# Gate logits of a matrix memory summed by a small product, and four value turns placed before a projection chunk

**Profiler page.** One profiled execution on the slowest core, in us unless ns is written; L12 is line 12 of the kernel. 1 busy time (PEld: TensorE's weight loads), 2 busy tenths in 40 slices (PEclk: granted clock), 3 DMA queues, 4 the chain that ended last, 5 costly groups with the idle time before them and its releaser, 6 DMA issues.

```text
span 2085.9 us, 25753 instructions
## 1 busy us (share of the span) xinstructions
PE 1991.9 (95%) x9672; PEld 1601.7 (77%) x9672; DVE 1135.1 (54%) x1717; ACT 781.2 (37%) x1328; POOL 401.5 (19%) x334
## 2 busy tenths in 40 slices
PE   7997899999999999999999999988898999999996
PEld 6885588888887788888889877766566788888885
DVE  6557457667666665454554354565524655344443
ACT  6435442322325222222332355556645442222222
POOL 3000009999300595000000000042001000000000
PEclk9998899999999999999999999999999999999998
DMA  5320036666431564332264433323215423333231
GB/s 154 91 68 21 24 97 213 202 203 200 141 98 58 174 197 139 101 96 86 80 158 111 121 112 107 106 76 116 62 60 169 144 78 89 96 101 101 88 93 50
DMA packets 275143, 233.60 MB, mean 112 GB/s; under 512 B 16679, under 2 KB 248482, under 8 KB 274520
## 3 DMA queue, kind: packets, MB, share of 16 engines
q1 hardware_dynamic: 255216, 164.19, 27.2%
q0 software_dynamic: 18224, 62.91, 9.6%
q10 hardware_dynamic: 1624, 5.45, 1.1%
HBM read 215.41 MB, written 12.58 MB: 109 GB/s over the span
## 4 chain that ended last, share of the span: by engine, by line
PE 86%; DVE 7%; ACT 4%; issue 1%; DMA 0%; POOL 0%; ACTq 0%; SPq 0%; DVEq 0%
PE bank L1049 26%; PE bank L1051 25%; PE bank L1050 25%; DVE wlo L1684 1%; PE bank L1598 1%; PE bank L1216 1%; ACT arena L730 1%; PE bank L1616 1%; PE bank L1323 1%; ACT whi L514 1%; PE bank L1474 1%; PE bank L1593 1%; PE bank L1101 1%; PE bank L1482 1%; ACT arena L894 1%
## 5 line engine op out<-in xcount | busy, mean ns | idle before, releaser
L1049 PE MATMUL bank<-xhi,whi 128*128 128x512 f32 x1768 | 699.5, 396 | 11.7 <-DVE xlo L1690 6.7
L1051 PE MATMUL bank<-xhi,wlo 128*128 128x512 f32 x1768 | 692.0, 391 | 0.0
L1050 PE MATMUL bank<-xlo,whi 128*128 128x512 f32 x1768 | 691.5, 391 | 0.0
L1684 DVE TENSOR_TENSOR wlo<-stage,whi 128x1024 fp32r<-128x1024 f32 x309 | 409.2, 1335 | 226.9 <-ACT whi L514 226.5
L514 ACT ACTIVATE whi<-stage 128x1024 fp32r<-128x1024 f32 x309 | 321.1, 1051 | 416.6 <-PE bank L1051 383.6
L1049 PEld LDWEIGHTS bank<-xhi,whi 128*128 128x128 f32 x1768 | 334.3, 189 | 90.4 <-issue 16.8
L1051 PEld LDWEIGHTS bank<-xhi,wlo 128*128 128x128 f32 x1768 | 333.7, 189 | 71.3
L1050 PEld LDWEIGHTS bank<-xlo,whi 128*128 128x128 f32 x1768 | 334.2, 189 | 67.8
L2005 DVE SCALAR_TENSOR_TENSOR H<-bank,sc,H 128x512 f32<-128x512 f32 x304 | 219.6, 748 | 84.1 <-PE bank L1051 83.5
L1049 PE MATMUL bank<-hidhi,whi 128*128 128x512 f32 x608 | 241.5, 397 | 3.2 <-DVE hidlo L2030 3.1
L1051 PE MATMUL bank<-hidhi,wlo 128*128 128x512 f32 x608 | 238.2, 392 | 0.0
(11 more groups left out here) (405 smaller groups left out, 1869.8 us busy)
## 6 DMA issues: line engine op xcount, KB each, us to landing
arena<-in_w_ada POOLq DMA_DIRECT2D x72, 512.0 KB, 4.0
stage<-in_w_in SPq DMA_DIRECT2D x71, 512.0 KB, 3.8
stage<-in_w_ff SPq DMA_DIRECT2D x64, 512.0 KB, 4.4
stage<-in_w_gate SPq DMA_DIRECT2D x44, 512.0 KB, 4.5
stage<-in_w_up SPq DMA_DIRECT2D x44, 512.0 KB, 3.8
stage<-in_w_down SPq DMA_DIRECT2D x44, 512.0 KB, 3.8
arena<-arena ACTq DMA_DIRECT2D x16, 256.0 KB, 5.5
stage<-in_w_proj_a SPq DMA_DIRECT2D x8, 512.0 KB, 3.9
```

The source lines that it names most:

```text
L1049: mm(out, sh, mh, start=start, stop=False, **kw)
L1050: mm(out, sh, ml, start=False, stop=False, **kw)
L1051: return mm(out, sl, mh, start=False, stop=stop, **kw)
L1684: V.tensor_tensor(wlo[:, static % SPLITS, :], stage[:, static % STAGES, :], whi[:, static % SPLITS, :].bitcast(F32), ALU.subtract).then_in ...
```

**Timings so far.**

| what | value |
|---|---|
| time, median of 3 runs | 2083.89 us (2082.97 to 2085.38) |
| profiled execution, its own time | 2087.97 us |
| its span in the profile | 2085.9 us |
| TensorE products busy | 1991.9 us, 95% |
| VectorE busy | 1135.1 us, 54% |
| ScalarE busy | 781.2 us, 37% |
| GpSimd busy | 401.5 us, 19% |
| chain that ended last, TensorE's share | 86% |
| mean granted TensorE clock | 0.976 of full |

**Reference program.**

```python
def mlstm_branch(...):
    ...
    q = jnp.einsum('bshd,hde->bhse', xch, w_mq)
    k = jnp.einsum('bshd,hde->bhse', xch, w_mk)
    v = jnp.einsum('bshd,hde->bhse', xmh, w_mv)
    gates = (jnp.einsum('bhse,heg->bgs', q, w_if[0]) + jnp.einsum('bhse,heg->bgs', k, w_if[1])
             + jnp.einsum('bhse,heg->bgs', v, w_if[2]) + b_if[None, :, None])
    hcell = mlstm_chunkwise(q, k, v, gates[:, :H], gates[:, H:])
    ...

def mlstm_chunkwise(q, k, v, i_pre, f_pre):
    ...
    logf = jax.nn.log_sigmoid(f_pre.astype(jnp.float32))
    ...
        b = jnp.cumsum(fc, axis=-1)
        dmat = jnp.where(tril, b[..., :, None] - b[..., None, :] + ic[..., None, :], -jnp.inf)
        ...
```

**Modification.** The partial sums of bank 7 are copied whole (128 rows) to `g32`. A product with `msel`, a 0/1 matrix that has ones at rows j, 32+j, 64+j and 96+j of column j (built at the start for another use), adds the four groups: columns 0 to 3 give the input logits in rows 0 to 3 of bank 6, columns 4 to 7 give the forget logits in rows 32 to 35. ScalarE reads them from there with the bias added, and writes `f4` and `c4` at row 0, without a transfer. The bias is loaded in two parts, at rows 0 and 32. VectorE's copy stands after the second of its eight low parts of the projection's input. TensorE runs the first four value turns and the two products before chunk 0, the last four turns after it.

```diff
-        b_if = sb("b_if_c", [8, 1])
+        b_if = sb("b_if_c", [32 + MH, 1])
...
-        g8 = tl(42)[0:8, :]
+        g32 = tl(42)
...
-            act.wait_ge(s("g8_ready"), 1)
-            A_(g8, g8, ACT.Identity, bias=b_if[:, 0:1]).then_inc(s("g8_ready"), 1)
-            act.wait_ge(s("g8_ready"), 2)
-            act.dma_start(f4, g8[4:8, :]).then_inc(s("f4_in"), 16)
-            act.wait_ge(s("f4_in"), 16)
+            act.wait_ge(s("f4_in"), 1)
+            link(A_(f4, bank[6][32:32 + MH, :], ACT.Identity, bias=b_if[32:32 + MH, 0:1]))
             link(A_(l4, f4, ACT.Abs))
             link(A_(l4, l4, ACT.Exp, scale=-1.0))
             A_(l4, l4, ACT.Ln, bias=1.0).then_inc(s("f_softplus"), 1)
 
+            A_(c4, bank[6][0:MH, :], ACT.Identity, bias=b_if[0:MH, 0:1]).then_inc(s("f4_in"), 1)
             act.wait_ge(x_ready, 8 * 8)
             for i in range(8):
                 act.wait_ge(s("vt_done"), i + 1 if i < 6 else 8)
...
-            pa_chunk(0)
-            for i in range(8):
+            def value_turn(i):
+
                 if i >= 4:
                     pe.wait_ge(s("vt_out"), i - 3)
                 for q in range(4):
                     ins = nc.tensor.transpose(bank[i % 4][:, q * P:(q + 1) * P], Dt[:, 4 * (i % 2) + q, (i // 2) * P:(i // 2 + 1) * P], ident[:, :])
                 ins.then_inc(s("vt_done"), 1)
+
+            for i in range(4):
+                value_turn(i)
+            pe.wait_ge(s("gate_rows"), 1)
+            for at in range(2):
+                ins = mm(bank[6][32 * at:32 * at + MH, :], msel[:, MH * at:MH * at + MH], g32, start=True, stop=True)
+            ins.then_inc(s("f4_in"), 1)
+            pa_chunk(0)
+            for i in range(4, 8):
+                value_turn(i)
             pa_chunk(1)
             pe.wait_ge(s("rows_ready"), 1)
...
             for kt in range(KT):
                 split_lo(7, kt, A[:, kt, :])
-
-            dve.wait_ge(s("gates_done"), 1)
-            link(V.tensor_copy(g8, bank[7][0:8, :]))
-            for rows in (32, 64):
-                link(V.tensor_tensor(g8, g8, bank[7][rows:rows + 8, :], ALU.add))
-            V.tensor_tensor(g8, g8, bank[7][96:104, :], ALU.add).then_inc(s("g8_ready"), 1)
+                if kt == 1:
+                    dve.wait_ge(s("gates_done"), 1)
+                    V.tensor_copy(g32, bank[7][:, :]).then_inc(s("gate_rows"), 1)
 
             dve.wait_ge(s("f_softplus"), 1)
...
-            link(V.tensor_tensor(c4, g8[0:MH, :], b4, ALU.subtract))
+            dve.wait_ge(s("f4_in"), 2)
+            link(V.tensor_tensor(c4, c4, b4, ALU.subtract))
...
-            pool.dma_start(b_if[:, :], t["b_if_2"].rearrange("a g -> g a")).then_inc(s("const_loaded"), 16)
+            for at in range(2):
+                pool.dma_start(b_if[32 * at:32 * at + MH, :], t["b_if_2"][:, MH * at:MH * at + MH].rearrange("a g -> g a")).then_inc(s("const_loaded"), 16)
```

More of the change, by code:

```diff
@@ L1159, in gate_low_rank @@
                 pe.wait_ge(s("in1_out"), 1)
-                pe.wait_ge(s("const_loaded"), 16 * 13)
+                pe.wait_ge(s("const_loaded"), 16 * 14)
                 g = [wgu[:, j * P:(j + 1) * P] for j in range(2)]
@@ L1759, in _ @@
             V.tensor_tensor(msel[:, :], msel[:, :], ident[:, 96:96 + META], ALU.add).then_inc(s("um_ready"), 1)
-            dve.wait_ge(s("const_loaded"), 16 * 13)
+            dve.wait_ge(s("const_loaded"), 16 * 14)
             junk = tl(26)[:, 0:64]
```

**Predicted.** The prediction took TensorE (95% busy) to bound the kernel. The shorter gate chain brings VectorE's rows for the scores 5.3 us earlier and later work just shifts: 2083.89 - 5.3 = 2078.6 us, range 2076.6 to 2081.3.

**Outcome.** Run time stayed within half a per cent, down by 0.41%.

| | before | after |
|---|---|---|
| time, median | 2083.89 us | 2074.18 us (2073.53 to 2076.39, 5 runs) |
| ratio, 95% interval | 1 | 0.9959 (0.9941 to 0.9977) |
| profiled execution, its own time | 2087.97 us | 2076.39 us |
| its span | 2085.9 us | 2074.6 us |

The spans differ by 11.3 us, and the first thing to settle is where. The timeline of TensorE after the change has these rows, which answer to rows 1 and 2; L1527 are the v gate products, L1564 the value turns, L1571 the two new products, L1601 the first score products, L1624 the first products with the values.

A forecast was written before the change was run, and what follows sets the result against it.

The forecast's parts named there:

- the clock at the hole: Second four value turns: a shorter hole should keep the clock up; at a granted 0.56 they took 3.67 us, not 1.91.
- terms of the stretch: Gate logits to first score product: products overlap in 1.10 us, Abs and score rows 5.3 us earlier, hole about 0.8 us.
- One term of the stretch: First score product on TensorE: starts about 5.4 us before its earlier 1504.94.
- work behind this point just shifts: TensorE-bound work behind the first score product: only moves earlier, 2083.89 - 5.3 = 2078.6 us.
- The way to be slower: Gate chain ends no earlier through ScalarE's and VectorE's new order, serial products add 2.2 us: 2086.1 us; slower 0.04.

**Why the prediction missed the range, with the right cause.**

**The main cause: TensorE's hole of 6.6 us closed because the gate chain got shorter, and the clock stayed up.** Before, TensorE stood still for 6.60 us between the first and the second four value turns, since ScalarE's copies of the turned values were queued behind the gate chain. After, it waits 0.85 us there. From the start of the v gate products to the first score product the profiled executions take 25.94 us before and 20.02 us after, 5.9 us less. With the new gate chain alone and the turns left where they were, this stretch took 19.34 us and the kernel 0.9962 of the time before; with the turns moved alone it took 25.69 us and the kernel 0.9993 (interval 0.9981 to 1.0006). With ten extra copies on ScalarE that opened the hole again (7.46 us) in the changed kernel, it took 28.04 us and the kernel 1.0017 of the time before. With the old chain and useless products in the hole, which kept the clock up through the second turns (2.28 us, not 3.67), the stretch took 25.37 us: the clock at the hole is worth about 0.6 us by itself, since the scores then wait for the gate chain. It takes both, the chain early and the hole closed.

**Most terms of the stretch were right.** The prediction said that the two small products would overlap for 1.10 us in all: they took 1.03. It said that Abs, the first step of the forget gate, would come 5.3 us earlier: counted from the v gate products, it came 5.35 us earlier (10.87 to 5.52), and VectorE's rows for the scores ended 5.3 us earlier (25.21 to 19.88 us after the same start). It said that the hole would shrink to 0.8 us: 0.85. Three things made room for it. VectorE had begun on the logits 3.42 us after their end, behind eight low parts of the projection's input, where now it starts its copy behind two of them; its copy and three sums had taken 2.82 us; and the transfer had cost ScalarE 1.94 us from its issue at 1487.93 to Abs at 1489.87, for 8 KB. Against these stand the turns and the two products that now run first. No run changed one of the three alone, so their shares are read from the traces and not shown apart. The Trainium skill, "DMA: Bandwidth & Descriptors", section "Anatomy of one DMA — SWDGE (gpsimd) path", states a fixed cost of about 2.0 us, whatever the size, for a transfer that GpSimd issues; this one was issued by ScalarE, and its 1.94 us are near that.

**One term of the stretch was half a microsecond too small.** The prediction let the first score product start 5.4 us earlier, and took 5.3 into its sum; it was 5.9. Before, the product followed VectorE's last row by 0.73 us, because TensorE itself was still in the second projection chunk, part of it at the low clock, and in the small products behind it. After, TensorE is there first, waits 0.40 us for the rows and starts right behind them. So the start gained more than the rows did, and what sets it now is the gate chain through VectorE: from Ln's end at 1485.30 to the last row at 1495.14 it is 9.8 us, and TensorE has only 0.40 us to spare.

**The step that failed: "work behind this point just shifts".** In the profiled executions it does not; it gets 1.6 us shorter. 145 us behind the first score product TensorE comes out of a gap of 2.20 us, the same gap in both kernels. Before, the clock then fell (0.69 of full on average over 5 us, which is 1.55 us lost); after, it stayed full. In eight profiled executions the fall was there in all four whose clock had fallen at the earlier hole (before, a second bias load, turns moved alone, hole put back) and in none of the four others. Extra products that filled the hole of the kernel before took the later fall away, and ten copies that opened the hole in the changed kernel brought it back. Both were expected before they ran. So the later fall went with the hole and not with the gate chain. How is not shown. The kernels also differ in when TensorE reaches the gap, each of them was profiled once and the changed one twice, and one fall 445 us ahead of the v gate products was there in four of the eight executions though nothing but the bias load differs up to there. The prediction had counted the clock at the hole alone.

**The sum.** 5.9 + 1.6 = 7.5 us, a ratio of 0.9964; the measured ratios are 0.9959 (0.9941 to 0.9977) and, on another occasion, 0.9964 (0.9948 to 0.9981). Both intervals also hold 0.9972, which 5.9 us alone would give, so the 1.6 us rest on the traces. The prediction had 5.3 us. From 2083.89 us, 7.5 us lead to 2076.4, just below the lower end of the forecast range (2076.6). The rest, down to 2074.18 us, is variation, and at 2.2 us it is the largest part of the 4.4 us between forecast and measurement: the kernel before ran from 2078.66 to 2089.25 us in 32 runs, the changed kernel from 2071.94 to 2081.55 in 11, with a median of 2078.04, which lies inside the forecast range. It goes with the clock: of the 32 runs, those below 2080 us had a mean granted clock of 0.981 to 0.983, those above 2087 us 0.976 or 0.977. In the profiled pair it shows as the 3.7 us by which the changed kernel reached the v gate products earlier. Eight profiled executions reached that point anywhere from 1470.59 to 1479.00 us; two of them, whose kernels are the same as the one before up to there, reached it at 1475.40 and 1472.89. The range was too narrow for a kernel whose single runs lie 10 us apart.

**The way to be slower** was that the chain would end no earlier while the products add their time. It did not happen; the chain ended 5.3 us earlier.

**The part of the change that brings nothing:** moving four value turns ahead of the projection chunk. It delays the two small products by 1.0 us (they start 3.73 us after the v gate products' start, 2.72 without), and with them the chain that sets the scores' start: 20.02 us with it, 19.34 without. In the time of the whole kernel this 0.7 us can't be seen (0.9964 and 0.9962). With the old chain, where the hole swallows TensorE's order, the stretch was 0.25 us shorter with it in one execution each; two executions of the old order lie 0.14 us apart (25.94 and, with only a second bias load added, 26.08), so that is hardly a gain.

**What to carry to other kernels.**

Look for the longest stop of the bounding engine and ask which short serial chain of small operations stands ahead of the copy that it waits for; taking a transfer and three small sums out of such a chain, and starting it ahead of six of the eight large operations in VectorE's queue, was worth more here than the order of TensorE's work. When a stop on TensorE goes or comes, compare the granted clock not only there but at every later gap: behind the same 2.2 us gap 1.6 us were lost or nothing. Before a gain of 0.3% is judged from one pair of traces, cut both at a point ahead of the change and see how much of the difference is there already: here a third of it.

**What the runs showed of the hardware.**

The clock goes between full and half, as the four turns in one trace show: 1.91 us at a granted 1.00 and 3.67 us behind the hole, in a stretch at 0.56. The Trainium skill, "TensorE: Matmul & The Clock Gate", section "HAM oscillation — how this bites in real kernels", says that a wait between bursts can return the array to half clock, so that the next burst starts slow. The hole of 6.6 us agrees with it: while TensorE stood still, the granted clock went from 1.00 in the microsecond up to 1491.94 us to 0.83 in the next and 0.50 in the one behind it.

Behind the same gap of 2.20 us the clock fell (0.69 to 0.73 over 5 us) or stayed at 1.00. It fell in the four executions in which it had also fallen at a hole of 6.6 to 7.5 us some 150 us earlier, and in none of the four others, one of which had its fall in the scores, just behind the filled hole. Whether the earlier fall itself matters or the moment at which TensorE reaches the gap was not separated.

Filling a hole with useless products kept the clock up in the hole, and it fell instead in the scores that followed (0.69, the scores 11.07 us in place of 9.42), behind a wait of only 1.12 us. In the changed kernel the same products, behind a wait of 0.40 us, ran at 1.00. So filling a hole can be followed by a fall elsewhere; that is one profiled execution, but the filled kernel was in any case no faster than before (1.0009, interval 0.9995 to 1.0023).
